# Gate groups of a projection moved into the last attention head, and GpSimd's attention work moved to VectorE

**Profiler page.** How to read it: one execution, slowest core, us unless ns; L and a number is a source line. 1 busy time by engine, 2 the same in 40 slices (tenths; PEclk the granted TensorE clock), 3 DMA queues, 4 the chain that set the end, 5 groups by cost and what they waited for, 6 DMA issues and landing times.

```text
span 1948.9 us, 36820 instructions; the slowest of 8 cores (1945.5 to 1948.9 us)
## 1 busy us (share of the span) xinstructions
PE 1824.9 (94%) x11876; PEld 902.7 (46%) x11876; DVE 1085.3 (56%) x2257; ACT 768.0 (39%) x1182; POOL 269.7 (14%) x343
## 2 busy tenths in 40 slices
PE   3699999999989989989999999889999999999998
PEld 1244444444434444455565556544444444444443
DVE  0566666666534762256666656643444566666666
ACT  5511111111296423678887888761137111111110
POOL 2000000000053210022222322220026000000000
PEclk7799999999999999999999999989999999999999
DMA  9945333345250230030000001104213111221104
GB/s 241 172 69 89 55 55 55 59 78 92 65 180 17 44 60 17 1 61 19 18 19 2 18 19 24 24 25 128 55 44 65 33 33 33 47 51 33 33 1 173
DMA packets 19669, 112.37 MB, mean 58 GB/s; under 512 B 2936, under 2 KB 4000, under 8 KB 11424
## 3 DMA queue, kind: packets, MB, share of 16 engines
q0 software_dynamic: 11184, 82.84, 23.2%
q1 hardware_dynamic: 8304, 27.16, 4.0%
HBM read 167.66 MB, written 16.78 MB: 95 GB/s over the span
## 4 chain that ended last, share of the span: by engine, by line
PE 76%; ACT 7%; issue 6%; DVE 6%; DMA 2%; POOL 1%; DVEq 0%; another core or an unknown queue 0%; ACTq 0%; POOLq 0%
PE psum L836 15%; PE psum L822 15%; PE psum L816 15%; PE psum L1033 4%; ACT arena L1247 3%; PE psum L975 3%; PE psum L1102 3%; PE psum L1085 3%; PE psum L922 3%; PE psum L1073 3%; PE psum L913 3%; PE psum L1009 3%; PE psum L884 2%; DMA arena<-wblob 2%; PE psum L865 2%
## 5 line engine op out<-in xcount | busy, mean ns | idle before, releaser
L1368 DVE SCALAR_TENSOR_TENSOR arena<-psum,arena 128x512 f32<-128x512 f32 x704 | 478.1, 743 | 0.3 <-DVE arena L1327 0.2
L1190 ACT ACTIVATE arena<-psum 128x512 f32<-128x512 f32 x176 | 104.9, 596 | 755.5 <-PE psum L816 755.4
L816 PE MATMUL psum<-arena 128*128 128x512 bf16 x1408 | 337.5, 381 | 15.4 <-ACT arena L1173 6.1
L836 PE MATMUL psum<-arena 128*128 128x512 bf16 x1408 | 335.9, 379 | 3.0 <-ACT arena L1146 1.3
L822 PE MATMUL psum<-arena 128*128 128x512 bf16 x1408 | 336.1, 382 | 0.0
L1357 DVE TENSOR_TENSOR arena<-arena,psum 128x512 bf16<-128x512 f32 x176 | 121.0, 688 | 354.2 <-PE psum L822 311.2
L1247 ACT ACTIVATE arena<-psum 128x1024 bf16<-128x1024 f32 (+1 forms) x288 | 273.4, 974 | 79.0 <-PE psum L1009 76.7
L816 PEld LDWEIGHTS psum<-arena 128*128 128x128 bf16 x1408 | 137.0, 98 | 184.1 <-issue 25.0
L836 PEld LDWEIGHTS psum<-arena 128*128 128x128 bf16 x1408 | 135.4, 98 | 175.9 <-issue 18.1
L822 PEld LDWEIGHTS psum<-arena 128*128 128x128 bf16 x1408 | 138.7, 98 | 168.5 <-issue 5.0
L1033 PE MATMUL psum<-arena 128*128 128x129 bf16 x2176 | 178.9, 223 | 17.3 <-DVE arena L1475 15.7
(11 more groups left out here) (112 smaller groups left out, 1827.3 us busy)
## 6 DMA issues: line engine op xcount, KB each, us to landing
arena<-wblob POOLq DMA_DIRECT2D x33, 1024.0 KB, 18.5
arena<-wblob POOLq DMA_DIRECT2D x21, 1536.0 KB, 13.3
arena<-xT POOLq DMA_DIRECT2D x4, 2048.0 KB, 20.8
xspill<-arena SPq DMA_DIRECT2D x4, 2048.0 KB, 7.0
arena<-xspill SPq DMA_DIRECT2D x4, 2048.0 KB, 13.1
outT<-arena SPq DMA_DIRECT2D x32, 256.0 KB, 2.5
arena<-wblob POOLq DMA_DIRECT2D x8, 768.0 KB, 7.8
arena<-ebscr SPq DMA_DIRECT2D x128, 4.0 KB
```

The costliest lines, as they stand in the source:

```text
L816: mm = pe.matmul(psum[:, j, :], wg[:, kc, j * 128:(j + 1) * 128], hb[T][:, kc, :], start=(kc == 0), stop=(kc == NCH - 1))
L836: mm = pe.matmul(psum[:, bank, :], wd[:, jj, d * 128:(d + 1) * 128], hid[:, jj, :], start=(jj == 0), stop=(jj == 1))
L1190: act.activation(fr[f].sg[key[2]][:], psum[:, key[2], :], AF.Silu).then_inc(s_silu[f], 1)
L1368: dve.scalar_tensor_tensor(xb[T][:, d, :], psum[:, fbank[f][("down", i, d)], :], ffn_hg[f][:, d:d + 1], xb[T][:, d, :], ALU.mult, ALU.add) ...
```

**Old kernel.**

- median of 3 runs: 1950.83 us (1950.23 to 2174.4)
- the profiled execution, its own time: 1950.47 us
- its span in the trace (slowest core; all cores): 1948.9 us (1945.5 to 1948.9)
- TensorE (PE) busy: 1824.9 us (94%)
- VectorE (DVE) busy: 1085.3 us (56%)
- ScalarE (ACT) busy: 768.0 us (39%)
- GpSimd (POOL) busy: 269.7 us (14%)
- chain that ended last: PE 76%, ACT 7%, issue 6%, DVE 6%

**Computes.**

```python
q = rmsnorm(q) * q_g
k = rmsnorm(k) * k_g
...
        p = jax.nn.softmax(logits, axis=-1)          # (B,H,2,Tq,Tk)
        attn = p[:, :, 0] - lam * p[:, :, 1]
        outs.append(jnp.einsum('bhqk,bkhe->bqhe', attn.astype(vb.dtype), vb))
    o = jnp.concatenate(outs, axis=1)               # (B,S,H,2d)
    o = rmsnorm(o) * sub_g * (1.0 - lam_init)
    return o.reshape(b, s, ATTN_WIDTH)
...
        gates = jax.nn.sigmoid(proj[..., COL_GATE:].astype(jnp.float32)).astype(x.dtype)
        y_a = diff_attention(q, k, v, rel_bias_table, q_norm_g[l], k_norm_g[l], lam,
                             lam_init, subln_g[l]) @ w_a_proj[l]
        y_b = spatial_gating(gu, gv, gmlp_ln_g[l], gmlp_ln_b[l], w_spatial[l],
                             b_spatial[l]) @ w_b_proj[l]
        merged = gates[:, :, 0] * y_a + gates[:, :, 1] * y_b
        x = x + g1[:, None, :] * (merged @ w_o[l])
```

**Change tried.** Eight gate groups in the last head's turns, and no arithmetic on GpSimd in attention.

Gate groups 0 to 7 join the fill of the last head, one in each diagonal turn, in the PSUM ring of banks 6 and 7. VectorE copies each to SBUF (`tgr`: four pieces of the even heads' q and k buffers and the four `qfb` buffers), and ScalarE takes the eight tanhs there after its last turn. Groups 8 to 11 take the places of 0 to 3 in the turns behind the last step; the other 20 are put between projection groups 8 to 27, and projection groups 0 to 7 stand alone. The reload of x from DRAM waits until the first eight products are gated. In all heads the two GpSimd multiplies of a finished block (gain, then row scale) become two VectorE operations that do both, two turns after the squares, and the norm multiply of k goes to VectorE too. GpSimd keeps only its DMA issues.

```diff
@@ -166,6 +166,8 @@
         for h in range(H):
             for u, t in enumerate(later[kind] if h else first[kind]):
                 fill.setdefault(36 * max(h - 1, 0) + t, []).append((kind, h, u))
+    for n, t in enumerate(MM_TURNS):
+        fill.setdefault(36 * (H - 1) + t, []).append(("ag", n, 0))
     return fill
 
 
@@ -293,10 +295,10 @@
     for n in range(8):
         out.append(("turn", NS + n))
         if n % 2 == 0:
-            out.append(("ag", n // 2))
+            out.append(("ag", 8 + n // 2))
     for n in range(32):
         out.append(("ay", n))
-        if n + 4 < 32:
+        if 8 <= n < 28:
             out.append(("ag", n + 4))
     return out
 
@@ -399,7 +401,6 @@
         gq = cA[:, A_GQ:A_GQ + 1]
         gk = cA[:, A_GK:A_GK + 1]
         g1h = der[:, 40:48]
-        gsb2 = bass.AP(gsb.tensor, gsb.offset, [list(gsb.ap[0]), [0, 2], [1, 128]])
 
         class FfnRoom:
             def __init__(self, at):
@@ -442,17 +443,18 @@
         Eb = [room.take(BF16, 1024).rearrange("p (m q) -> p m q", m=2) for _ in range(4)]
         tb_ = [room.take(F32, 128) for _ in range(4)]
         odb = [room.take(F32, 256).rearrange("p (s e) -> p s e", s=2) for _ in range(3)]
-        ogb = [room.take(F32, 256).rearrange("p (s e) -> p s e", s=2) for _ in range(3)]
         onb = [room.take(BF16, 256).rearrange("p (s e) -> p s e", s=2) for _ in range(4)]
         rcb = [room.take(F32, 8) for _ in range(4)]
         ssb = [room.take(F32, 8) for _ in range(4)]
         junkb = [room.take(F32, 128) for _ in range(2)]
         qfb = [room.take(F32, TB) for _ in range(4)]
         room.at = max(room.at, X_OFF + 49152)
+        t_end = room.at
         psqb = [room.take(BF16, TB) for _ in range(3)]
         plrb = [room.take(F32, TB) for _ in range(3)]
-        room = Room(X_OFF + 49152, H_OFF)
+        room = Room(t_end, H_OFF)
         tga = [room.take(F32, TB) for _ in range(4)]
+        tgr = [v for m in (qTs[0], kTs[0]) for v in (m[:, 0:2 * TB].bitcast(F32), m[:, 2 * TB:4 * TB].bitcast(F32))] + qfb
         tya = [room.take(F32, TB) for _ in range(2)]
 
         s_const = sem("const_loaded")
@@ -529,12 +531,12 @@
         s_oq = sem("subln_squares")
         s_oe = sem("subln_means")
         s_or = sem("subln_rs")
-        s_og = sem("subln_gained")
         s_on = sem("subln_scaled")
         s_tr = sem("transposes")
         s_a = sem("attention_written")
         s_ga = sem("a_gate_mm")
         s_ya = sem("a_proj_mm")
+        s_agc = sem("a_gate_copied")
         s_tg = sem("a_gate_tanh")
         s_my = sem("a_gated")
         s_m = sem("merged")
@@ -585,6 +587,7 @@
             sp.wait_ge(s_xs[1], 16)
             sp.dma_start(out=cBs[:], in_=cB_d).then_inc(s_cB, 16)
             sp.wait_ge(s_a, 64)
+            sp.wait_ge(s_my, 8)
             for T in range(NT):
                 sp.wait_ge(s_xs[T], 16)
                 if T == 3:
@@ -643,29 +646,6 @@
             pool.tensor_scalar(sta[:, 16:17], sta[:, 12:13], sta[:, 15:16], -1.0, ALU.mult, ALU.mult).then_inc(s_lb, 1)
 
         def pool_turn(pool, t):
-            if t - 4 in block_of:
-                q = block_of[t - 4]
-                rs = ssb[q % 4][:, 4:6]
-                pool.wait_ge(s_or, q + 1)
-                pool.wait_ge(s_og, q + 1)
-                if q >= 4:
-                    pool.wait_ge(s_tr, q - 3)
-                pool.tensor_tensor(onb[q % 4][:], ogb[q % 3][:],
-                                   bass.AP(rs.tensor, rs.offset, [list(rs.ap[0]), [1, 2], [0, 128]]),
-                                   ALU.mult).then_inc(s_on, 1)
-            if t - 2 in block_of:
-                q = block_of[t - 2]
-                pool.wait_ge(s_od, 2 * q + 2)
-                pool.tensor_tensor(ogb[q % 3][:], odb[q % 3][:], gsb2, ALU.mult).then_inc(s_og, 1)
-            for kind, h, u in fill.get(t - 2, []):
-                if kind == "nrm" and UNITS[u][0] == "k":
-                    n = 8 * h + u
-                    T = UNITS[u][1]
-                    pool.wait_ge(s_plr, n + 1)
-                    if h >= 2:
-                        pool.wait_ge(s_S, 36 * (h - 1))
-                    pool.tensor_tensor(kTs[h % 2][:, T * TB:(T + 1) * TB], qfb[n % 4][:], plrb[n % 3][:],
-                                       ALU.mult).then_inc(s_kn, 1)
             if t >= 0 and t % 36 == 0 and 2 <= t // 36 + 2 < H:
                 h = t // 36 + 2
                 pool.wait_ge(s_vm, 4 * (h - 1))
@@ -958,13 +938,28 @@
                 pe.wait_ge(s_pln, 8 * old[1] + old[2] + 1)
             elif old[0] == "v":
                 pe.wait_ge(s_v, 4 * old[1] + old[2] + 1)
+            elif old[0] == "ag":
+                pe.wait_ge(s_agc, old[1] + 1)
             else:
                 pe.wait_ge(s_a, old[1] + 1)
+
+        def pe_a_gate(pe, n, bank):
+            i, T, dd = n // 8, (n % 8) // 2, n % 2
+            if n % 8 == 0:
+                pe.wait_ge(*q_loaded(("a", i)))
+            wg = w8(q_slot(("a", i))[:, 2048:4096], 8)
+            for kc in range(NCH):
+                mm = pe.matmul(psum[:, bank, :], wg[:, kc, dd * 128:(dd + 1) * 128], hb[T][:, kc, :],
+                               start=(kc == 0), stop=(kc == NCH - 1))
+            mm.then_inc(s_ga, 1)
 
         def pe_projection(pe, key):
             kind, h, u = key
             bank = pbank[key]
-            if kind == "mm":
+            if kind == "ag":
+                pe_pbank_free(pe, key)
+                pe_a_gate(pe, h, bank)
+            elif kind == "mm":
                 what, T = UNITS[u]
                 sl = q_slot(("att", h))
                 w = w8(sl[:, 0:1024] if what == "q" else sl[:, 1024:2048], 8)
@@ -1045,7 +1040,7 @@
                 q = block_of[t - LAG_T]
                 key = ("T", q)
                 pt = psum[:, pbank[key], 0:128].bitcast(BF16)
-                pe.wait_ge(s_on, q + 1)
+                pe.wait_ge(s_on, 2 * (q + 1))
                 pe_pbank_free(pe, key)
                 for sub in range(2):
                     mm = pe.transpose(pt[:, sub * 128:(sub + 1) * 128], onb[q % 4][:, sub, :], idb[:])
@@ -1062,17 +1057,11 @@
                 i, T, dd = n // 8, (n % 8) // 2, n % 2
                 w = q_slot(("a", i))
                 if key[0] == "ag":
-                    if n % 8 == 0:
-                        pe.wait_ge(*q_loaded(("a", i)))
-                    if n >= 4:
+                    if n >= 12:
                         pe.wait_ge(s_tg, n - 3)
                     else:
                         pe.wait_ge(s_E, NS)
-                    wg = w8(w[:, 2048:4096], 8)
-                    for kc in range(NCH):
-                        mm = pe.matmul(psum[:, n % 4, :], wg[:, kc, dd * 128:(dd + 1) * 128], hb[T][:, kc, :],
-                                       start=(kc == 0), stop=(kc == NCH - 1))
-                    mm.then_inc(s_ga, 1)
+                    pe_a_gate(pe, n, n % 4)
                 else:
                     if n == 0:
                         pe.wait_ge(s_a, 64)
@@ -1271,19 +1260,22 @@
                 act.activation(ss[:, 2:4], ss[:, 0:2], AF.Ln, bias=EPS).then_inc(s_oe, 1)
                 act.wait_ge(s_oe, q + 1)
                 if q >= 4:
-                    act.wait_ge(s_on, q - 3)
+                    act.wait_ge(s_on, 2 * (q - 3))
                 act.activation(ss[:, 4:6], ss[:, 2:4], AF.Exp, scale=-0.5).then_inc(s_or, 1)
 
         def act_last(act):
+            for n in range(8):
+                act_turn(act, NS + n)
+            for n in range(8):
+                act.wait_ge(s_agc, n + 1)
+                act.activation(tgr[n][:], tgr[n][:], AF.Tanh, scale=0.5).then_inc(s_tg, 1)
             for key in A_STEPS:
-                if key[0] == "turn":
-                    act_turn(act, key[1])
-                elif key[0] == "ag":
+                if key[0] == "ag":
                     n = key[1]
                     act.wait_ge(s_ga, n + 1)
-                    if n >= 4:
+                    if n >= 12:
                         act.wait_ge(s_my, n - 3)
-                    elif n == 0:
+                    elif n == 8:
                         act.wait_ge(s_qn, 32)
                         act.wait_ge(s_kn, 32)
                         act.wait_ge(s_pst, 64)
@@ -1461,7 +1453,7 @@
 
             rc = rcb[q % 4]
             if q >= 3:
-                dve.wait_ge(s_og, q - 2)
+                dve.wait_ge(s_on, 2 * (q - 2))
             dve.reciprocal(rc[:, 0:4].rearrange("p (s m) -> p s m", s=2),
                            psum[:, 4:6, 128:258:129]).then_inc(s_rc, 1)
             dve.wait_ge(s_rc, q + 1)
@@ -1487,14 +1479,31 @@
                 for sub in range(2):
                     dve.wait_ge(s_od, 2 * q + sub + 1)
                     if q >= 4:
-                        dve.wait_ge(s_on, q - 3)
+                        dve.wait_ge(s_on, 2 * (q - 3))
                     if q >= 1:
                         dve.wait_ge(s_oq, 2 * q + sub - 1)
```

(30 more changed lines are left out.)

**Predicted.** The projection stage was taken as bound by TensorE. From 1950.8 us, 15.4 us go (13.8 for eight gate groups, 1.56 for the wait) and 4 us for VectorE are added: 1939 us, range 1931 to 1951.

**Effect.** Change in run time: -0.96%.

| | before | after |
|---|---|---|
| median of 4 runs | 1951.99 us (1950.23 to 2174.4) | 1932.17 us (1931.61 to 1933.28) |
| ratio | | 0.9904, 95% interval 0.9892 to 0.9917 |
| spans of the cores in the profiled execution | 1945.5 to 1948.9 us | 1924.3 to 1930.6 us |

A forecast was written before the change was run, and what follows sets the result against it.

The forecast's parts named there:

- The wait in front of the projection: At the projection stage's head, TensorE's 1.56 us wait for the last transposes should go with all turns before the first tanh.
- its second cause: Before the projection, GpSimd's multiply, behind the last Ln and Exp, also delays the last transposes; part of the 1.56 us wait.
- The last head: Eighth head takes eight gate groups, each hiding about 1.3 us of waiting for VectorE; no change, give or take 2 us.
- the clock's part: In the eighth head, 8 x 0.4 = 3.4 us should come back from the clock, held at 1.00 by denser work.
- VectorE's price in the first seven heads: First seven heads: 10.2 us of new VectorE work a head holds TensorE 0.6 us a head, 4 us in all.
- the unsized "some": First seven heads: some VectorE time comes back since nothing of GpSimd's runs beside it any more; no size given.
- the bound of 82%: First seven heads: VectorE's busy share, 64% before, becomes at most 82% with the new work.
- The other side: VectorE 0.5 us late at all 56 diagonal turns of seven heads: 28 us, giving 1963 us, slower but still within 2%.

The follow-up runs named there:

- the exchange alone: From the kernel before, GpSimd's multiplies become VectorE's, gate groups and tanhs staying as they were; 1951.66 us, ratio 0.9999.
- the side work: The changed kernel with GpSimd again multiplying, at the old places and sizes, a scratch buffer nobody reads; 1948.48 us in the profiled execution.

**Why the prediction was right, and which of its terms was off.**

**Main cause.** The kernel got 19 us faster because eight gate groups of TensorE work left the projection stage, which TensorE bounds without a gap, and cost nothing where they went. That stage, from the first projection matmul to the first output matmul, shrank from 104.7 to 90.9 us on every core, 13.8 us, which is eight times the 1.73 us of a group. A wait in front of it (1.9 us), the last head (1.2 us) and the first seven heads (1.5 us) gave the smaller rest. With only the groups moved, together with the new order of the tanhs, and GpSimd and VectorE sharing their work as before, the kernel took 1933.76 us, ratio 0.9904 (0.9881 to 0.9928): the whole gain, as far as the interval tells. With only GpSimd's work given to VectorE it took 1951.66 us, ratio 0.9999 (0.9989 to 1.0009): none of it.

**The wait in front of the projection: right, its second cause not.** The prediction counted 1.56 us for the last transposes, which came late because the last Ln and Exp stood behind a tanh between two table loads, and named GpSimd's multiply behind them as well. Taking all turns before the first tanh brought the stretch from the last block to the first projection matmul from 8.5 to 6.7 us. With GpSimd's multiply kept and the new order it was 6.8 us; with the multiply on VectorE and the old order it was 8.3 us. So the order was the cause. The trace shows a table load of 1.28 us at each of those changes between functions, with the next operation starting 0.01 us behind it; the Trainium skill, "ScalarE: Activation LUTs", section "What ACT_TABLE_LOAD costs", states about 1283 ns for the load itself, and the trace agrees.

**The last head: right in mechanism, the clock's part too small.** The prediction said that the groups stand in the diagonal turns, in front of TensorE's waits for VectorE's block results, and that the rest comes back from the clock; it put the waiting at 1.3 us a group, the clock at 3.4 us in all and the head at no change, give or take 2 us. It fell from 48.8 to 47.6 us (median of cores) and from 50.5 to 47.6 on the core that had been slowest. Both halves showed. On that core TensorE's idle time fell by 9.1 us, from 11.16 to 2.02 us, near the 10.6 us that the prediction counted. Its busy time rose by only 6.3 us for 13.8 us of added work, so the clock gave back 7.6 us and not 3.4; on the cores with the highest clock before, 0.93, it gave some 4 us. With the same eight groups put into other turns of that head, the waits for VectorE's blocks came back at 10.3 us and the head took 59.1 us. And the granted clock, a mean of 0.83 on that core before, where waits broke up TensorE's work and part of the stretch ran at the lower of its two levels, was 1.00 with the groups in place. Before, the head took 48.2 to 50.5 us on different cores, at clocks of 0.93 to 0.83; after, 47.3 to 47.6 on all, at 1.00.

**VectorE's price in the first seven heads: the term that was mis-sized.** The prediction summed 10.2 us of new VectorE work a head, took back "some" for GpSimd falling silent, and charged 0.6 us a head, 4 us in all. Measured: 1.5 us less, 405.0 us against 406.5, in the changed kernel and with the exchange alone. That is the larger part of the 7 us between forecast and result; the rest is 1.2 us in the last head and small shifts, most of them where the change does nothing. Two sizes were off. The new work was 8.3 us a head and not 10.2, as the 128x128 operations took 0.35 us (priced at 0.45 from an operation that GpSimd was holding up) and the 128x512 ones 0.69. And the step that failed is the unsized "some": in 400 us of those heads, 52 us of added operations came with 31 us given back by others, since the bias multiply fell from 412 to 285 ns (128x256) and from 609 to 421 (128x512), and the squares from 360 to 285, once nothing of GpSimd's ran beside them. VectorE's busy time rose by 16.8 us in six heads, its share from 62% to 67% and not to the bound of 82%. TensorE's waits for block results in the second to seventh head, 4.3 us before, are gone from the trace after.

That the silence of GpSimd paid for the work was tested. An estimate first: the 221 us that VectorE was busy before in six heads and the 50 us of new operations make 271 us. With GpSimd again multiplying, on a buffer that nobody reads, beside the changed kernel, VectorE was busy 270 us in the six heads and the seven heads took 421.9 us, 16.9 us more. With GpSimd silent and the new VectorE operations simply done twice, they took 436.2 us, and the second to seventh head 24 to 29 us more, by core, for 50 us of work. So VectorE had no room to spare past what it now carries, and 4 us for the exchange would have been far too little without the relief. Why the seven heads end 1.5 us shorter, and not just equal, was not isolated further; the exchange alone shows the same 1.5 us.

**How the relief works.** In the trace, VectorE operations with two inputs in SBUF are long only when a GpSimd multiply runs beside them: one of 0.28 us, begun 0.12 us after a GpSimd multiply of 0.67 us, took 0.69 us and ended 0.14 us after it. Operations that read PSUM keep their length in all kernels (406 ns for the 128x128 tensor_scalar). The Trainium skill, "SBUF — State Buffer", section "Who interferes with whom", states that a VectorE instruction with two SBUF inputs contends with a GpSimd instruction that reads SBUF, and one with at most one SBUF input outside the two-port modes does not. By that rule the bias and squares operations, which ran beside GpSimd's multiplies, should shrink and the PSUM ones not, and the trace agrees on both. The norm multiply of q, with two inputs in SBUF but never beside a GpSimd multiply, took 746 ns before and after.

**The other side.** The prediction's way to 1963 us, VectorE late at all 56 diagonal turns, did not come about. Doubling the new work reached that time, 1967.64 us, but only in part by that way: in the second to seventh head on one core the value products waited for VectorE 10.7 us in 20 places, the transposes another 9.3 us in 11 for its row scaling, and the granted clock fell to 0.98.

**What to carry to other kernels.**

Independent matmul work belongs in front of a wait, in the very turn where the wait falls: the same eight groups cost nothing there and 11.5 us one to three turns away. When work goes from GpSimd to VectorE, price both sides: add the new operations, and take off what the operations with two SBUF inputs lose to GpSimd now, read from the spread of their durations with and without a GpSimd multiply beside them. In an in-order queue, put what a bottleneck waits for ahead of a function that forces a table load, above all if that function itself waits for later work.

**What the hardware showed that was not expected.**

GpSimd at work on a buffer nobody reads slowed the seven heads by 16.9 us, with only about 100 us of GpSimd multiplies in six of them. Which of the operations with two inputs in SBUF pays depends on timing: in the kernel before it was the bias multiply (412 against 285 ns) and, less, the squares (360 against 285), with the side work the row scaling (525 against 349) and the squares (418 against 285), while the bias multiply stayed at 296. Mostly it matters which of the two begins first. In 400 us of the kernel before, on one core, 40 bias multiplies of 128x256 began 0.04 to 0.26 us before the GpSimd multiply that they overlapped, and all of them kept 0.28 to 0.29 us. Of 26 that began after it, the median took 0.69 us and the longest 1.36. With the side work, on the same core, where the row scaling and a GpSimd multiply start on the same signal, 29 row scalings took 0.78 to 0.79 us in place of 0.35 although the trace has them begin 0.02 to 0.03 us ahead; five that began 0.09 us ahead kept 0.35.
